# A hybrid decoder layer: the next batch's memory projection and front stages merged with the SSM tail at batch boundaries

### Which function is being tuned?

```python
def reference(x, mem, g_pre, w_in, ...):           # x (32, 2048, 1024) f32, mem (32, 256, 1024) f32
    h = rmsnorm(x, g_pre); proj = h @ w_in         # 1024 -> 2048
    val, gate = proj[..., :1024], proj[..., 1024:]
    y_pool = pool_mixer(val[..., :384], ...)       # causal window means, per-group 96x96 map
    y_ssm = s5_mixer(val[..., 384:768], ...)       # complex diagonal SSM, gelu, GLU
    y_att = memory_attention(val[..., 768:], mem)  # 4 heads, 256 memory tokens of the same batch row
    y = concatenate([y_pool, y_ssm, y_att]) * silu(gate)
    return x + rmsnorm(y @ w_out, g_post)

def memory_attention(q, mem, g_mem, w_kv):
    kv = rmsnorm(mem, g_mem) @ w_kv                # once per batch row
    ...softmax(q k / 8) v
```

### What was edited?

At a boundary the memory projection (now a generator with steps), A, the halo reset and B1 of the next tile follow E in one generator, which is merged with D2; B1 takes one PSUM bank there instead of two, and its chunks come in another order. The V half of the memory projection is evicted by ScalarE instead of VectorE. E takes the banks `R_m[2], R_w[1]` in place of `R_T, R_m[2]`. In every tile the idle rounds of D2 go from three to two.

```diff
-    def st_kv(b):
+    def gen_kv(b, pool):
         for mb in range(2):
             xs = xb[mb]
             S.op(SY, lambda e, xs=xs, mb=mb, b=b: e.dma_start(out=xs.v(), in_=mem_d[b, mb * 128:(mb + 1) * 128, :]),
                  writes=[xs], dma=xs.name)
-        norm_transpose_pair(xb, [0, 128], 512, scale_cols=8)
+        nt_front(xb)
+        yield
+        yield
+        nt_back([0, 128], 512, scale_cols=8)
+        yield
         for a in range(2):
-            pb = bank("m")
+            pr = pool.take()
...
+            yield
         for mc in range(2):
-            pb = bank("m")
+            pr = pool.take()
...
-            S.op(V, lambda e, mc=mc, pb=pb: e.tensor_copy(out=Vv.v([[1, 256]], off=mc * 256), in_=pb.v([[1, 256]])),
-                 reads=[pb], writes=[Vv])
+            S.op(A, lambda e, mc=mc, pr=pr: e.activation(out=Vv.v([[1, 256]], off=mc * 256), in_=pr.v([[1, 256]]),
+                                                         func=AF.Copy), reads=pr.bufs, writes=[Vv])
+            yield
+
+    def st_kv(b):
+        for _ in gen_kv(b, Pool_([R_m[2], R_w[1]])):
+            pass
+
+    def gen_boundary(b, i, nxt):
+        yield from gen_E(b, i, [R_m[2], R_w[1]])
+        yield from gen_kv(nxt[0], Pool_([R_m[2], R_w[1]]))
+        yield from gen_A(*nxt)
+        st_reset_halo(nxt[0])
+        yield from gen_B(*nxt, CHUNKS_B1S + CHUNKS_B1P, Pool_([R_w[0]]))
...
-    def gen_D2(b, i, d2_idle=3):
+    def gen_D2(b, i, d2_idle=2):
...
+        elif nxt is not None:
+            merge(gen_D2(b, i), gen_boundary(b, i, nxt))
+            st_D1c(b, i)
+            st_reset_state()
         else:
-            merge(gen_D2(b, i), gen_E(b, i, [R_T, R_m[2]]))
+            merge(gen_D2(b, i), gen_E(b, i, [R_m[2], R_w[1]]))
             st_D1c(b, i)
-            if nxt is not None:
-                st_kv(nxt[0])
-                st_A(*nxt)
-                st_reset_halo(nxt[0])
-                st_B(*nxt, CHUNKS_B1)
-                st_reset_state()
         st_F(b, i)
```

More of the change, by code:

```diff
@@ L747, in st_kv @@
                  writes=[xs], dma=xs.name)
-        norm_transpose_pair(xb, [0, 128], 512, scale_cols=8)
+        nt_front(xb)
[3 more added lines that the diff above has]
+        yield
         for a in range(2):
-            pb = bank("m")
+            pr = pool.take()
             for dc in range(8):
[L752 to L755, removed]
+                mm(pr.v([[1, 256]]), wkv.v([[1, 128]], off=dc * 512 + a * 128), hT.v([[1, 256]], off=dc * 512),
+                   dc == 0, dc == 7, [wkv, hT], pr.bufs)
+            S.op(A, lambda e, a=a, pr=pr: e.activation(out=kT.v([[1, 256]], off=a * 256), in_=pr.v([[1, 256]]),
+                                                       func=AF.Copy, scale=0.125), reads=pr.bufs, writes=[kT])
+            yield
@@ L756, in st_kv @@
         for mc in range(2):
-            pb = bank("m")
+            pr = pool.take()
             for dc in range(8):
-                mm(pb.v([[1, 256]]), hT.v([[1, 128]], off=dc * 512 + mc * 128), wkv.v([[1, 256]], off=dc * 512 + 256),
-                   dc == 0, dc == 7, [wkv, hT], [pb])
-            S.op(V, lambda e, mc=mc, pb=pb: e.tensor_copy(out=Vv.v([[1, 256]], off=mc * 256), in_=pb.v([[1, 256]])),
-                 reads=[pb], writes=[Vv])
+                mm(pr.v([[1, 256]]), hT.v([[1, 128]], off=dc * 512 + mc * 128), wkv.v([[1, 256]], off=dc * 512 + 256),
+                   dc == 0, dc == 7, [wkv, hT], pr.bufs)
```

### Where does the old version spend its time?

One profiled execution on the slowest core, in us unless ns is written; L12 is line 12 of the kernel. 1 busy time (PEld: TensorE's weight loads), 2 busy tenths in 40 slices (PEclk: granted clock), 3 DMA queues, 4 the chain that ended last, 5 costly groups with the idle time before them and its releaser, 6 DMA issues.

```text
span 2099.4 us, 26525 instructions; the slowest of 8 cores (2067.8 to 2099.4 us)
## 1 busy us (share of the span) xinstructions
PE 1440.1 (69%) x9232; PEld 720.5 (34%) x9232; DVE 715.3 (34%) x1085; ACT 763.6 (36%) x1104; POOL 601.0 (29%) x754
## 2 busy tenths in 40 slices
PE   0002688888874877778874878787874878787864
PEld 0002333434332433434332433333332443433331
DVE  4386033333342132423342142424241151414251
ACT  2211453535324243535324252535324252535321
POOL 1010312424232142424231232324221323333323
PEclk9997689797976879897976989798976989898967
DMA  5700201212111111212111111111101201121102
GB/s 107 156 10 2 80 31 41 81 41 81 37 55 44 67 61 41 81 40 81 41 51 50 61 61 60 62 60 61 61 31 51 90 31 63 59 72 50 61 21 70
DMA packets 36771, 120.85 MB, mean 58 GB/s; under 512 B 5056, under 2 KB 7840, under 8 KB 36640
## 3 DMA queue, kind: packets, MB, share of 16 engines
q1 hardware_dynamic: 32736, 111.23, 15.7%
q0 software_dynamic: 2752, 3.74, 1.3%
q10 hardware_dynamic: 1152, 4.19, 0.9%
HBM read 89.33 MB, written 33.55 MB: 59 GB/s over the span
## 4 chain that ended last, share of the span: by engine, by line
PE 47%; DVE 13%; POOL 11%; DMA 10%; ACT 10%; issue 7%; SPq 1%; DVEq 0%; POOLq 0%; ACTq 0%
PE ps_all L629 43%; POOL arena L593 7%; DMA arena<-x 7%; DVE arena L593 4%; ACT arena L682 2%; POOL arena L692 2%; PE ps_all L708 2%; DMA arena<-w_in 2%; DVE arena L1114 2%; DVE arena L330 2%; ACT arena L713 1%; DVE arena L998 1%; POOL arena L689 1%; PE ps_all L1005 1%; ACT arena L701 1%
## 5 line engine op out<-in xcount | busy, mean ns | idle before, releaser
L593 POOL TENSOR_TENSOR arena<-arena 128x512 bf16<-128x512 f32 (+8 forms) x352 | 422.3, 1206 | 896.5 <-DVE arena L593 629.8
L629 PE MATMUL ps_all<-arena,wi 128*128 128x512 bf16 (+1 forms) x2304 | 566.2, 403 | 63.2 <-DVE arena L1114 50.7
L629 PEld LDWEIGHTS ps_all<-arena,wi 128*128 128x128 bf16 (+1 forms) x2304 | 257.9, 116 | 347.0 <-issue 143.9
L629 PE MATMUL ps_all<-wo,arena 128*128 128x512 bf16 (+1 forms) x1152 | 258.5, 382 | 38.5 <-POOL arena L593 20.5
L1114 DVE SCALAR_TENSOR_TENSOR arena<-ps_all,arena,gpost 128x1024 f32<-128x1024 f32 x64 | 82.1, 1283 | 480.7 <-POOL arena L692 356.3
L593 DVE TENSOR_TENSOR arena<-ps_all,arena 128x512 f32<-128x512 f32 x128 | 88.5, 691 | 254.5 <-PE ps_all L629 103.6
L629 PEld LDWEIGHTS ps_all<-wo,arena 128*128 128x128 bf16 (+1 forms) x1152 | 109.5, 98 | 187.2 <-issue 63.3
L708 PE MATMUL ps_all<-identb,arena 128*128 128x128 bf16 x576 | 64.7, 281 | 150.2 <-ACT arena L701 84.3
L629 PE MATMUL ps_all<-arena 64*128 64x512 bf16 (+1 forms) x256 | 81.7, 479 | 101.1 <-ACT arena L1056 69.2
L682 ACT ACTIVATE arena<-ps_all 128x1024 bf16<-128x1024 f32 x64 | 65.5, 1024 | 235.0 <-PE ps_all L629 227.1
L629 PE MATMUL ps_all<-arena,Kc 128*128 128x512 bf16 x384 | 144.8, 537 | 0.0
(11 more groups left out here) (107 smaller groups left out, 1685.6 us busy)
## 6 DMA issues: line engine op xcount, KB each, us to landing
arena<-x SPq DMA_DIRECT2D x128, 512.0 KB, 3.9
out<-arena SPq DMA_DIRECT2D x64, 512.0 KB, 2.9
arena<-w_in SPq DMA_DIRECT2D x8, 512.0 KB, 7.4
arena<-w_in ACTq DMA_DIRECT2D x8, 512.0 KB, 5.7
arena<-mem SPq DMA_DIRECT2D x8, 512.0 KB, 3.9
wo<-w_out POOLq DMA_DIRECT2D x5, 256.0 KB, 3.9
wkv<-w_kv POOLq DMA_DIRECT2D x8, 128.0 KB, 6.8
wo<-w_out POOLq DMA_DIRECT2D x4, 192.0 KB, 4.1
```

The source lines that it names most:

```text
L593: S.op(eng, lambda e: e.tensor_tensor(out=out, in0=a, in1=b, op=op), reads=reads, writes=writes)
L629: S.op(P, lambda e: e.matmul(out, lhsT=lhsT, rhs=rhs, start=start, stop=stop), reads=reads, writes=writes)
```

### How fast was the old version?

| what | value |
|---|---|
| time, median of 2 runs | 2164.4 us (2155.09 to 2173.7) |
| the profiled execution's own time | 2100.91 us |
| span of its slowest core, granted clock | 2099.4 us, 0.853 |
| TensorE matmul busy | 1440.1 us (69%) |
| ScalarE / VectorE / GpSimd busy | 763.6 / 715.3 / 601.0 us |
| chain that ended last | PE 47%, DVE 13%, POOL 11%, DMA 10%, ACT 10%, issue 7% |

### What happened to the run time?

The edit saved 0.67% of the run time.

The changed kernel took 2072.7 us (median of 13 runs), the kernel before 2090.43 us (median of 12). The ratio of the two kernels is 0.9933, 95% interval 0.9912 to 0.9955: faster by 0.7%, about 14 us, where 36 us were forecast. The two runs of before that are shown ahead of the prediction (2164.4 us) fell in disturbed, slower executions, which the ratio leaves out (so it is not the quotient of the two medians), and the forecast of 2128 us is best read as a ratio of 0.983.

A forecast was written before the change was run, and what follows sets the result against it. The prediction took a serial chain of waits to bound each batch boundary. Net 8 us at three boundaries (24 us) plus 12 us from twelve other tiles gave 36 us off 2164, so 2128 us, range 2088 to 2164.

The forecast's parts named there:

- D2's delay at a boundary: At a batch boundary, memory transposes ahead of D2's third group on TensorE make D2 end later, by an estimated 10 us.
- the 14 us that the overlap was to hide: At each batch boundary, 14 of the 30 us middle stretch between D2 and B1 were taken as hidden inside D2.
- The second x front: At D2's end, the next tile's second norm front stays exposed, waiting for its buffers and a load of 3.92 us.
- The shorter idle: Three idle rounds to two in D2: touches the other twelve tiles, 1 us a tile, 12 us.
- The single PSUM bank: In B1 at a boundary, each chunk waits for its eviction; eight such gaps give back 6 us.
- The tiles inside a row: Twelve tiles away from the boundaries: projection chunks land behind waiting matmuls, D2 starts one chunk earlier; 1 us each, 12 us.
- The way to the other side: At boundaries, D2 grows by all it hides and single-bank B1 costs about 7 us more each: 2185 us in all.

### Why was the prediction right in most of its mechanisms and wrong in their sum?

The main cause of the measured outcome: the overlap gained almost nothing at the boundaries. A boundary (from the end of D1a to the output projection) went from 103.2 to 101.1 us: B1 started 10.5 us sooner, where 14 were forecast, and its single PSUM bank gave 8.4 back, where 6 were forecast. What the forecast did not see is that the shorter idle of the same change works against the overlap, since it puts the next batch's norm fronts one place further back in the program order. With the third idle round restored at the three boundaries alone it took 94.2 us, and the kernel 0.9800 of the time before (42 us less of 2090) in place of 0.9933 (14 us). Each part alone gave as much as both together or more: the shorter idle in the kernel before 0.9928 (15 us), the overlap with the old three rounds 0.9866 (28 us). So the shorter idle costs more at the boundaries than it brings elsewhere.

Of the 22 us between forecast and result the boundaries make up about 18 (three times 5.9) and the other tiles about 4.

- **The failed step: D2's delay at a boundary, put at 10 us, was 15.7, so that the 14 us that the overlap was to hide were 10.5.** The prediction took 30 us that could be hidden, less 10 by which D2 itself ends later, and left about 6 exposed. From D2's first output matmul to its last GLU matmul took 28.2 us before and 43.9 after, on average over cores and boundaries; some 7 us stayed exposed behind it; from the end of D1a to B1's first matmul it went from 84.4 to 73.9 us. The prediction saw the places rightly (the memory front behind the first Gelu, the x fronts at D2's end, the memory transposes ahead of D2's third group), but not what the first x front costs there: it stands behind the first Sigmoid on ScalarE, its transposes stand ahead of D2's last GLU matmuls on TensorE, and TensorE waited 5.13 us for it. With that front issued four rounds earlier (and its transposes and the second front one), D2 took 38.9 us, 10.7 more than before, B1 started 5.7 us sooner and the kernel took 0.9872. The second x front did stay exposed, as forecast, but the load of x was no longer in the chain of waits.
- **The shorter idle was priced for the other twelve tiles only.** The prediction worked out the boundary with the order that two rounds give, and did not ask what the third round was worth there. One idle round less in D2 leaves the next batch's stages one place further back against D2. The memory front and the first x front then start 10.7 and 33.7 us after D2's first output matmul; with three rounds they stand ahead of the first Gelu and the first Sigmoid and start after 4.3 and 25.5 us, and B1 follows D2's last GLU matmuls without a wait. The boundary takes 101.1 us with two rounds and 93.6 with three, 7.5 us at each of three: 5.3 before B1 and 2.1 in it, where the mean granted clock was 0.90 and 0.99. Keeping two rounds and moving only the boundary's stages one round ahead brought 95.6 us and a ratio of 0.9836, so the order is the greater part. This is how the Trainium skill, "PSUM — Partial Sum Buffer", section "Engine vs sequencer instructions", describes these engines: the ScalarE queue is strictly first in, first out, and matmuls start and complete in program order. The traces agree: the first x front's squares start at 648.74 us, 0.50 us after the start of the Sigmoid ahead of them (648.24), though nothing ties the two by data and the x rows had landed over 10 us before.
- **The single PSUM bank, put at 6 us, took 8.4 us.** The mechanism held, a wait for the eviction behind every chunk: TensorE waits 0.83 to 0.89 us for ScalarE between every two chunks, eight times, about 7 us. Over cores and boundaries TensorE's idle time in B1 rose from 0.9 to 7.8 us. The rest is busy time, 17.9 to 19.5 us, and that is in part the granted clock: the first 9 us of B1 ran at a mean of 0.55, where two chunks took some 3.6 us each, and the others at 1.00 took 1.9 us; before, the first 9 us ran at 0.70. Giving B1 a second bank, and nothing else, brought it from 27.2 to 18.4 us and the kernel to 0.9806.
- **The tiles inside a row, put at 12 us in all, gave about 8.** They are 0.7 us shorter each in the trace of the changed kernel (8 us for twelve) and 1.2 us in the kernel before with the shorter idle alone (14 us), so the size was near. As forecast, a projection chunk now stands between the Gelu and the GLU matmuls, and the 1.73 us wait there is gone; the other two waits stayed.
- **The way to the other side** (D2 grows by what it hides, and one bank costs 7 us) came true in part: 8.4 of the 10.5 us were given back, so a boundary gained 2.1 us.

Open: the difference between 0.7 and 1.2 us inside a row may be scatter between executions. The change also moved the V half's eviction to ScalarE and gave attention other banks; neither was put back alone, so what they are worth is not shown. Whether the second bank and the earlier place at the boundary add up was not tried.

### What carries over to other kernels?

When a stage is merged into another, look at the order that this gives on every engine, not at rounds: a front one place later can stand behind an activation that waits on a long chain. A change of spacing made for one kind of tile must be priced in every merge that uses it. Before a stage that had two PSUM banks is given one, ask what other work TensorE will have to fill the gaps; where there is none, each chunk pays its eviction in full (here 0.83 to 0.89 us).

### What did the runs show of the hardware?

The granted clock at the start of B1 went with what TensorE did before it. After the change it had waited 2.07, 1.64 and 1.32 us between short transposes, and two chunks ran at half speed (3.57 and 3.55 us, against 1.89), which is the 1.2 GHz level. With three idle rounds D2's last six GLU matmuls took the slow stretch (2.77 us, where six took 1.46 earlier in that run) and ran straight into B1, the first chunk took 2.68 us and the second 1.89; the mean granted clock of B1 was 0.99 there, and 0.90 with two rounds (over cores and boundaries). The gaps of 0.84 to 0.89 us inside B1 did not bring it down.

A switch of ScalarE's function table cost 1.28 us: with three idle rounds the load at 630.83 us followed on copies that ended at 630.81, and the Gelu started at 632.12. The Trainium skill, "ScalarE: Activation LUTs", section "What ACT_TABLE_LOAD costs", gives about 1.28 us for the load, which agrees, and about 2.66 us in all with a drain; here, from the end of the copies to the Gelu, 1.31 us passed, so no such drain shows.
